# Moving the first attention block's q, k and v work ahead of the gate phase, and computing the gate log in place

## The chip, the cores and the metric

The kernel runs on the 8 cores of one Trainium2 chip. Each core computes one batch element, with all weights for itself, and nothing is exchanged between cores. The metric is the device time in microseconds (us) of the slowest core. The engines of a core are named as in the profile: PE (TensorE, matmuls and transposes) with PEld (its weight loads), DVE (VectorE), ACT (ScalarE), POOL (GpSimd), SP (SyncE). Each works through its own list of instructions strictly in order; they meet through semaphores.

## What is computed

A decoder layer: RMSNorm, one wide input projection, sliding-window attention with rotary embedding, chunked gated linear attention, two output projections merged by gates, a final projection with residual and RMSNorm. Cut to what matters here:

```python
h = rms_norm(x, norm_w)
proj = h @ w_in             # a_q a_k a_v a_gate | b_q b_k b_v b_gate b_low | m_a m_b
q = rope(a_q, positions); k = rope(a_k, positions); v = a_v
o_a = sliding_window_attention(q, k, v, sinks) * silu(a_gate)
y_a = o_a @ w_a_proj

gk = b_low @ b_gate_up + b_gate_bias            # rank 16 -> 512
log_a = log_sigmoid(gk) / 16
b = cumsum(log_a) within chunks                 # feeds the linear attention
...
merged = sigmoid(m_a) * y_a + sigmoid(m_b) * y_b
out = rms_norm(x + merged @ w_out, final_norm_w)
```

## The kernel before

Each core has 2048 tokens in 16 blocks of 128, in two halves of 8 blocks (`H` = 0, 1). A helper `Prog.op` appends every instruction to the list of its engine, in the order of the Python program, and works out its waits from the tiles it reads and writes (`R_FS[0]` and so on). So the order of the source is the order on each engine. Only PE leaves out waits on itself; the other engines also wait for their own earlier writes.

The first half goes through these stages, the second through the same from the attention on:

1. Norm (`p1_head`, `p1_tail`): x is loaded, normalised and transposed into `hT`, block by block.
2. `emit_rope_tables`: ten DVE steps over `FS[0]`, `FS[1]`, `FS[2]` and two Sin activations fill `sin_t` and `cos_t`.
3. `emit_phase2` (L811): the gate phase. POOL sets `FS[3]` (`blT`) to one; two groups of 8 bf16 matmuls (L817) make `b_low`, each copied by DVE (L821); then for each of 8 blocks an fp32 matmul with `gup` (L830), on ACT Exp (L832) and Ln (L834), an fp32 matmul with a triangle for the running sum (L842), an ACT copy to `b_all` (L844), and four two-column fp32 products for the chunk decay (L851). Exp wrote a half of `FS[0]` (`fe`), Ln a half of `FS[1]` (`fl`); even and odd blocks use the two halves.
4. Attention setup of block 0, `a_stage1_all` (L615): `a_qproj` (16 bf16 matmuls 128x512, L376), `a_rope_q` (three DVE steps L460, L464, L466 into `FS[0]` and `FS[1]`, a POOL add L468 into `HS[0]`), `a_kv` (8 matmuls into `tp5`, then DVE), `a_gate` (16 matmuls, Tanh L501 into `FS[2]`, DVE L503), `a_mproj` (16 matmuls, Tanh L511), and `a_qkT` (8 transposes of `HS[0]`, an ACT copy L392, two transposes of `kdup` L522 and L523, an ACT copy L525).
5. The attention loop over 8 blocks. Its first steps are `a_scores(0, 0)` (L549), `a_qproj` of block 1, `a_pv(0, 0)` (L589).
6. The linear attention loop, which also norms the second half's x; then the second `emit_phase2`, for the second half; then `c_T`, `c_P`, `c_tail`: the output projection, for which x is loaded again into `FS[0]`, `FS[1]`, `FS[2]` in turn (L779), added by DVE (L792).

Projections alternate between the PSUM tiles `bigA` and `bigB` (`nextbig`). Weights of the first half come through POOL's DMA queue (L333) in the order wlow, q, kv, a_gate, m_a, w_a, issued in the first 15 us, and are stored back as bf16 (L360) for the second half.

The lines of the driver that the change touches:

```python
            if H == 0:
                emit_rope_tables()
            if H == 0:
                emit_phase2()
            ...
            a_stage1_all(0, blk0)
```

Of the kernel before, what the change touches and what calls it, by code (L numbers as in the profile page):

```python
# [11 lines left out]
AF = mybir.ActivationFunctionType  # L12
# [98 lines left out]
def build(dbg=None):  # L111
# [31 lines left out]
    with contextlib.ExitStack() as es:  # L143
# [6 lines left out]
        P = Prog(nc)  # L150
        R = {}

        def res(name):
            if name not in R:
                R[name] = Res(name)
            return R[name]
# [289 lines left out]
        def a_qproj(i):  # L446
            n_, sl = i, i % 2
            tsel = slice(i * 128, (i + 1) * 128)
            bg, Rbg = nextbig()
            Wt, Wr = wt("q")  # L450
            tm_proj(bg, Rbg, hT, tsel, [R_hT[i]], Wt, Wr, 0, 1024)
            return bg, Rbg

        def a_rope_q(n, bg, Rbg):
            q4 = bg[:].rearrange("p (h t j) -> p h t j", t=2, j=32)
            tA4 = FS[0][:].rearrange("p (h t j) -> p h t j", t=2, j=32)
            tB4 = FS[1][:].rearrange("p (h t j) -> p h t j", t=2, j=32)
            cosb = cos_t[:, n, :]
            sinb = sin_t[:, n, :]
            P.op("vector", lambda e: e.tensor_tensor(out=tA4, in0=q4, in1=cosb.unsqueeze(1).unsqueeze(1).to_broadcast([128, 16, 2, 32]), op=ALU.mult),  # L460
                 reads=[Rbg] + ROPE, writes=[R_FS[0]])

            def fn(e):
                e.scalar_tensor_tensor(out=tB4[:, :, 0, :], in0=q4[:, :, 1, :], scalar=-1.0, in1=sinb.unsqueeze(1).to_broadcast([128, 16, 32]),  # L464
                                       op0=ALU.mult, op1=ALU.mult)
                return e.tensor_tensor(out=tB4[:, :, 1, :], in0=q4[:, :, 0, :], in1=sinb.unsqueeze(1).to_broadcast([128, 16, 32]), op=ALU.mult)  # L466
            P.op("vector", fn, reads=[Rbg] + ROPE, writes=[R_FS[1]])
            P.op("gpsimd", lambda e: e.tensor_tensor(out=HS[0][:], in0=FS[0][:], in1=FS[1][:], op=ALU.add),  # L468
                 reads=[R_FS[0], R_FS[1]], writes=[R_HS[0]])

        def a_kv(i, n):
            sl = n % 3
            tsel = slice(i * 128, (i + 1) * 128)
            tm_proj(tp5f, R_tp5, hT, tsel, [R_hT[i]], WKV, R_WKV, 0, 256)
            k4 = tp5f[:, 0:128].rearrange("p (g t j) -> p g t j", t=2, j=32)
            tAk = OGT[:, 0, 0:128].rearrange("p (g t j) -> p g t j", t=2, j=32)
            tBk = OGT[:, 0, 128:256].rearrange("p (g t j) -> p g t j", t=2, j=32)
            cosb = cos_t[:, n, :]
            sinb = sin_t[:, n, :]

            def fn(e):
                e.tensor_tensor(out=tAk, in0=k4, in1=cosb.unsqueeze(1).unsqueeze(1).to_broadcast([128, 2, 2, 32]), op=ALU.mult)
                e.scalar_tensor_tensor(out=tBk[:, :, 0, :], in0=k4[:, :, 1, :], scalar=-1.0, in1=sinb.unsqueeze(1).to_broadcast([128, 2, 32]),
                                       op0=ALU.mult, op1=ALU.mult)
                e.tensor_tensor(out=tBk[:, :, 1, :], in0=k4[:, :, 0, :], in1=sinb.unsqueeze(1).to_broadcast([128, 2, 32]), op=ALU.mult)
                return e.tensor_copy(out=vaug[sl][:, :, 0:64], in_=tp5f[:, 128:256].rearrange("p (g d) -> p g d", d=64))
            P.op("vector", fn, reads=[R_tp5] + ROPE, writes=[R_OGT[0], R_vaug[sl]])

            def fn(e):
                a_ = OGT[:, 0, 0:128].rearrange("p (g d) -> p g d", d=64)  # L490
                b_ = OGT[:, 0, 128:256].rearrange("p (g d) -> p g d", d=64)
                e.tensor_tensor(out=kdup[:, :, 0, :], in0=a_, in1=b_, op=ALU.add)
                return e.tensor_tensor(out=kdup[:, :, 1, :], in0=a_, in1=b_, op=ALU.add)
            P.op("vector", fn, reads=[R_OGT[0]], writes=[R_kdup])
# [120 lines left out]
        def a_stage1_all(i, n):  # L615
            bg, Rbg = a_qproj(i)
            a_rope_q(n, bg, Rbg)
            a_kv(i, n)
            a_gate(i)
            a_mproj(i)  # L620
            a_qkT(i, n)
# [189 lines left out]
        def emit_phase2():  # L811
            P.op("gpsimd", lambda e: e.memset(FS[3][0:32, :], 1.0), writes=[R_FS[3]])
            for t in range(BPH * 128 // 512):
                def fn(e, t=t):
                    last = None
                    for c in range(8):
                        last = e.matmul(pk4[0:16, 0:512], lhsT=wlow[:, c, :], rhs=hT[:, c, t * 512:(t + 1) * 512],  # L817
                                        start=(c == 0), stop=(c == 7))
                    return last
                P.op("tensor", fn, reads=R_hT[t * 4:(t + 1) * 4] + [res("wlow")], writes=[R_pk4])  # L820
                P.op("vector", (lambda t: lambda e: e.tensor_copy(out=blT[0:16, t * 512:(t + 1) * 512], in_=pk4[0:16, 0:512]))(t),  # L821
                     reads=[R_pk4], writes=[R_blT])
            def p2_x(i):
                pg = ps6 if i % 2 == 0 else ps7
                Rpg = R_ps6 if i % 2 == 0 else R_ps7
                fe = FS[0][:, 0:512] if i % 2 == 0 else FS[0][:, 512:1024]
                fl = FS[1][:, 0:512] if i % 2 == 0 else FS[1][:, 512:1024]
                Rfe = res(f"fe{i % 2}")
                Rfl = res(f"fl{i % 2}")
                P.op("tensor", lambda e: e.matmul(pg[:, 0:512], lhsT=blT[0:17, i * 128:(i + 1) * 128], rhs=gup_sb[0:17, :], start=True, stop=True),  # L830
                     reads=[R_blT, res("gup")], writes=[Rpg])
                P.op("scalar", lambda e: e.activation(out=fe, in_=pg[:, 0:512], func=AF.Exp, scale=-1.0),  # L832
                     reads=[Rpg], writes=[Rfe, R_FS[0]])
                P.op("scalar", lambda e: e.activation(out=fl, in_=fe, func=AF.Ln, bias=1.0),  # L834
                     reads=[Rfe], writes=[Rfl, R_FS[1]])

            def p2_y(i):
                pg = ps6 if i % 2 == 0 else ps7
                Rpg = R_ps6 if i % 2 == 0 else R_ps7
                fl = FS[1][:, 0:512] if i % 2 == 0 else FS[1][:, 512:1024]  # L840
                Rfl = res(f"fl{i % 2}")
                P.op("tensor", lambda e: e.matmul(pg[:, 0:512], lhsT=triL[:], rhs=fl, start=True, stop=True),  # L842
                     reads=[Rfl] + CONSTS, writes=[Rpg])
                P.op("scalar", lambda e: e.activation(out=b_all[:, i, :], in_=pg[:, 0:512], func=AF.Copy),  # L844
                     reads=[Rpg], writes=[R_b[i]])

                def fn(e):
                    last = None
                    for h in range(4):
                        cc = (i * 4 + h) * 2  # L850
                        last = e.matmul(pk4[:, cc:cc + 2], lhsT=fl[:, h * 128:(h + 1) * 128], rhs=triL[:, 126:128],  # L851
                                        start=True, stop=True)
                    return last
                P.op("tensor", fn, reads=[Rfl] + CONSTS, writes=[R_pk4])

            for k_ in range(2):
                for nm_, RF in (("fe", R_FS[0]), ("fl", R_FS[1])):
                    r_ = res(f"{nm_}{k_}")
                    r_.w = RF.w
                    r_.r = dict(RF.r)  # L860
            p2_x(0)
            for i in range(BPH):
                if i + 1 < BPH:
                    p2_x(i + 1)
                p2_y(i)
            for k_ in range(2):
                for nm_, RF in (("fe", R_FS[0]), ("fl", R_FS[1])):
                    for c_, v_ in res(f"{nm_}{k_}").r.items():
                        RF.r[c_] = max(RF.r.get(c_, 0), v_)
            P.op("scalar", lambda e: e.activation(out=decay[:], in_=pk4[:, 0:BPH * 8].rearrange("p (m two) -> p m two", two=2)[:, :, 1],  # L870
                                                  func=AF.Exp),
                 reads=[R_pk4], writes=[R_decay])
# [3 lines left out]
        for H in range(NHALF):  # L876
# [14 lines left out]
            if H == 0:  # L891
                emit_rope_tables()
            if H == 0:
                emit_phase2()
            if dbg == "p2":
                dump_and_finish(); done = True; break

            a_stage1_all(0, blk0)
            for i in range(BPH):
                n = blk0 + i  # L900
                nxt = i + 1 < BPH
# [169 lines left out]
```

How the kernel before makes its waits and increments, by code:

```python
                def body(e):  # L97
                    for waits, fn, sem, step in self.lists[ename]:
                        for s, v in waits:
                            e.wait_ge(s, v)
                        if fn is not None:
                            fn(e).then_inc(sem, step)
```

## Time and profile before

| | us |
|---|---|
| median of two timed runs (983.24 and 986.28) | 984.76 |
| the profiled execution | 980.65 |
| its span, slowest core (core 1) | 979.3 |
| span of the other cores | 970.2 to 979.0 |
| PE busy in the span | 812.3 (83%) |
| DVE, ACT, POOL busy | 442.7, 376.7, 269.7 |
| PE share of the chain that ended last | 57% |
| first gate phase, L817 to the last L851 | 48.9 to 101.2 |

### The profile page before, as it was taken

How to read it: one execution, taken by the hardware profiler on the slowest of the kernel's cores; microseconds unless marked ns; L12 is line 12 of the kernel's file. 1: busy time of each engine (PE TensorE's matmuls, PEld its weight loads, DVE VectorE, ACT ScalarE, POOL GpSimd, SP SyncE). 2: the span in 40 equal slices, each digit the busy share in tenths (PEclk: the TensorE clock that was granted, in tenths of full speed). 3: DMA queues.
4: the chain of work that ended last, by engine and by line, in shares of the span. 5: the costliest groups of instructions: out<-in, count | busy, mean ns of one | idle time of the engine just before them, and what ended most of it. 6: DMA issues, size and time to landing. Idle time of an engine off the chain costs nothing.

```text
span 979.3 us, 13828 instructions; the slowest of 8 cores (970.2 to 979.3 us)
## 1 busy us (share of the span) xinstructions
PE 812.3 (83%) x4952; PEld 417.8 (43%) x4952; DVE 442.7 (45%) x725; ACT 376.7 (38%) x588; POOL 269.7 (28%) x211
## 2 busy tenths in 40 slices
PE   0289979999939999996699957999997999999693
PEld 0135444545414444443255423455553444544251
DVE  1310267776723444445100444767765444454243
ACT  2543233443423444444232522444343343443253
POOL 5000023222403454546200001222221445455100
PEclk9975799999978999998755998999999999999797
DMA  9999202600198119005901660000024200002045
GB/s 194 242 197 200 99 1 38 158 2 1 24 156 144 44 44 361 27 22 162 259 30 65 235 194 24 1 2 1 2 90 169 87 1 1 1 1 86 22 151 172
DMA packets 24837, 90.77 MB, mean 93 GB/s; under 512 B 3121, under 2 KB 4273, under 8 KB 20930
## 3 DMA queue, kind: packets, MB, share of 16 engines
q1 hardware_dynamic: 12114, 68.36, 20.7%
q0 software_dynamic: 12656, 21.53, 14.8%
q8 instruction: 40, 0.66, 0.3%
q14 instruction: 27, 0.22, 0.1%
HBM read 82.05 MB, written 29.36 MB: 114 GB/s over the span
## 4 chain that ended last, share of the span: by engine, by line
PE 57%; DMA 13%; DVE 10%; issue 9%; ACT 6%; POOL 3%; SPq 0%; DVEq 0%; ACTq 0%; POOLq 0%
PE bigA L376 22%; PE bigB L376 16%; DMA out<-fs 4%; PE ps L842 3%; DMA ws<-w_in 3%; DMA fs<-x 3%; PE tp L385 3%; PE ps L830 3%; PE pk L851 2%; DVE p_sb L571 2%; DVE oa L726 2%; DMA ws<-w_b 1%; PE tp L376 1%; ACT fs L501 1%; ACT fTo L392 1%
## 5 line engine op out<-in xcount | busy, mean ns | idle before, releaser
L376 PE MATMUL bigA<-ws,hT 128*128 128x512 bf16 x1024 | 245.6, 395 | 13.8 <-DMA ws<-w_in 7.5
L376 PE MATMUL bigB<-ws,hT 128*128 128x512 bf16 x768 | 177.4, 385 | 7.7 <-DMA ws<-w_in 5.2
L376 PEld LDWEIGHTS bigA<-ws,hT 128*128 128x128 bf16 x1024 | 101.0, 102 | 133.1 <-issue 33.4
L468 POOL TENSOR_TENSOR hs<-fs 128x1024 bf16<-128x1024 f32 x16 | 37.6, 2348 | 278.8 <-DVE fs L466 197.9
L376 PEld LDWEIGHTS bigB<-ws,hT 128*128 128x128 bf16 x768 | 73.6, 99 | 91.9 <-issue 12.9
L571 DVE TENSOR_TENSOR p_sb<-p_sb,mask 128x512 bf16<-128x512 bf16 x120 | 89.7, 787 | 16.0 <-ACT p_sb L565 16.0
L601 POOL TENSOR_TENSOR oa<-ogt,sg 128x256 bf16<-128x256 f32 x64 | 45.9, 717 | 184.3 <-DVE ogt L598 184.3
L565 ACT ACTIVATE p_sb<-ps 128x1024 bf16<-128x1024 f32 x60 | 61.5, 1025 | 80.9 <-PE ps L549 72.5
L376 PE MATMUL bigB<-ws,fTo 128*128 128x512 bf16 x384 | 86.8, 379 | 4.1 <-DVE fs L659 1.9
L385 PE MATMUL tp<-ident,hs 128*128 128x128 bf16 x320 | 28.6, 241 | 40.9 <-ACT hT L392 22.9
L376 PEld LDWEIGHTS bigB<-ws,fTo 128*128 128x128 bf16 x384 | 37.1, 98 | 47.6 <-issue 6.2
L752 POOL TENSOR_TENSOR ga<-fs,ga 128x1024 bf16<-128x1024 f32 x16 | 34.0, 2126 | 75.0 <-DVE fs L750 75.0
L392 ACT ACTIVATE fTq<-tp 128x1024 bf16<-128x1024 bf16 x48 | 48.9, 1018 | 15.0 <-PE tp L385 14.8
L392 ACT ACTIVATE fTo<-tp 128x1024 bf16<-128x1024 bf16 x32 | 32.8, 1024 | 54.6 <-PE tp L385 54.6
L661 POOL TENSOR_TENSOR sg<-fs,bnw_bc 128x1024 bf16<-128x1024 f32 x16 | 37.5, 2347 | 45.2 <-DVE fs L659 45.2
L693 ACT ACTIVATE oa<-ps 128x256 bf16<-128x256 f32 x64 | 24.6, 384 | 63.1 <-PE ps L689 57.6
L460 DVE TENSOR_TENSOR fs<-bigA,cos_t 128x1024 f32<-128x1024 f32 x14 | 17.1, 1223 | 64.5 <-PE bigA L376 64.5
L589 PE MATMUL pk<-vaug,p_sb 128*128 128x65 bf16 x496 | 25.8, 195 | 23.0 <-DVE p_sb L571 17.3
L718 POOL TENSOR_TENSOR S_b<-fs,decay 128x1024 bf16<-128x1024 f32 x15 | 43.1, 2873 | 0.0
L385 PEld LDWEIGHTS tp<-ident,hs 128*128 128x128 bf16 x320 | 22.5, 108 | 45.2 <-issue 43.0
L385 PE MATMUL tp<-ident,oa 128*128 128x128 bf16 x256 | 20.3, 224 | 22.3 <-DVE oa L726 10.2
L851 PEld LDWEIGHTS pk<-triL,fs 128*128 128x128 f32 x128 | 31.3, 334 | 16.5 <-issue 16.5
(152 smaller groups left out, 1122.8 us busy)
## 6 DMA issues: line engine op xcount, KB each, us to landing
fs<-x SPq DMA_DIRECT2D x32, 512.0 KB, 4.6
ws<-w_in POOLq DMA_DIRECT2D x14, 1024.0 KB, 29.9
out<-fs SPq DMA_DIRECT2D x16, 512.0 KB, 4.8
ws<-w_a POOLq DMA_DIRECT2D x2, 1024.0 KB, 85.9
wscr_q<-ws SPq DMA_DIRECT2D x1, 2048.0 KB, 14.7
wscr_ga<-ws SPq DMA_DIRECT2D x1, 2048.0 KB, 15.3
wscr_ma<-ws SPq DMA_DIRECT2D x1, 2048.0 KB, 14.8
wscr_wa<-ws SPq DMA_DIRECT2D x1, 2048.0 KB, 6.8
```

What stands on the lines that cost most here:

```text
L376: last = e.matmul(ps_tile[:, j0:j0 + w_], lhsT=lhs[:, c, lhs_sel], rhs=Wt[:, c, wcol0 + j0:wcol0 + j0 + w_], start=(c == 0), stop=(c == 7))
L385: last = e.transpose(out=tp5[:, chunk0 + k, :], in_=src[:, k * 128:(k + 1) * 128], identity=ident[:])
L392: P.op("scalar", lambda e: e.activation(out=o_, in_=tp5[:, chunk0:chunk0 + nchunks, :], func=AF.Copy), reads=[R_tp5], writes=list(dst_res))
L468: P.op("gpsimd", lambda e: e.tensor_tensor(out=HS[0][:], in0=FS[0][:], in1=FS[1][:], op=ALU.add), reads=[R_FS[0], R_FS[1]], writes=[R_HS[0]])
L565: P.op("scalar", lambda e: e.activation(out=p_sb[u][:], in_=S5, func=AF.Exp, scale=0.125), reads=[R_ps6, R_ps7], writes=[R_psb[u]])
L571: last = e.tensor_tensor(out=p_sb[u][:, par, :, :, :], in0=p_sb[u][:, par, :, :, :], in1=mask2[:].unsqueeze(2).to_broadcast([128, 2, 2, 12 ...
L601: P.op("gpsimd", lambda e: e.tensor_tensor(out=OA[sl][:, qd * 256:(qd + 1) * 256], in0=OGT[:, u, :], in1=SG[sl][:, qd * 256:(qd + 1) * 256 ...
L661: P.op("gpsimd", lambda e: e.tensor_tensor(out=SG[i % 2][:].rearrange("p (h v) -> p h v", h=4), in0=FS[0][:].rearrange("p (h v) -> p h v", ...
L718: return e.tensor_tensor(out=S_b[:], in0=FS[2][:].rearrange("p (h v) -> p h v", h=4), in1=dcb, op=ALU.mult)
L752: P.op("gpsimd", lambda e: e.tensor_tensor(out=ga[:, i, :], in0=FS[1][:], in1=ga[:, i, :], op=ALU.add), reads=[R_FS[1], R_ga[i]], writes=[ ...
L830: P.op("tensor", lambda e: e.matmul(pg[:, 0:512], lhsT=blT[0:17, i * 128:(i + 1) * 128], rhs=gup_sb[0:17, :], start=True, stop=True), read ...
L851: last = e.matmul(pk4[:, cc:cc + 2], lhsT=fl[:, h * 128:(h + 1) * 128], rhs=triL[:, 126:128], start=True, stop=True)
```

## The change

Three things. In the gate phase the log is computed in place: Exp writes a half of `FS[2]` and Ln overwrites it there, so `FS[0]` and `FS[1]` are no longer used by it; the bookkeeping names one tile per parity (`fl0`, `fl1`) in place of two. In the first half, `a_qproj`, `a_rope_q`, `a_kv` and `a_qkT` of block 0 stand ahead of `emit_phase2`. `a_gate` and `a_mproj` of block 0 stay behind it. The second half still calls `a_stage1_all`; its gate phase has only the in-place form.

```diff
             def p2_x(i):
...
-                fe = FS[0][:, 0:512] if i % 2 == 0 else FS[0][:, 512:1024]
-                fl = FS[1][:, 0:512] if i % 2 == 0 else FS[1][:, 512:1024]
-                Rfe = res(f"fe{i % 2}")
+                fl = FS[2][:, 0:512] if i % 2 == 0 else FS[2][:, 512:1024]
                 Rfl = res(f"fl{i % 2}")
...
-                P.op("scalar", lambda e: e.activation(out=fe, in_=pg[:, 0:512], func=AF.Exp, scale=-1.0),
-                     reads=[Rpg], writes=[Rfe, R_FS[0]])
-                P.op("scalar", lambda e: e.activation(out=fl, in_=fe, func=AF.Ln, bias=1.0),
-                     reads=[Rfe], writes=[Rfl, R_FS[1]])
+                P.op("scalar", lambda e: e.activation(out=fl, in_=pg[:, 0:512], func=AF.Exp, scale=-1.0),
+                     reads=[Rpg], writes=[Rfl, R_FS[2]])
+                P.op("scalar", lambda e: e.activation(out=fl, in_=fl, func=AF.Ln, bias=1.0),
+                     reads=[Rfl], writes=[Rfl, R_FS[2]])
...
             if H == 0:
+                bg0, Rbg0 = a_qproj(0)
+                a_rope_q(0, bg0, Rbg0)
+                a_kv(0, 0)
+                a_qkT(0, 0)
                 emit_phase2()
...
-            a_stage1_all(0, blk0)
+            if H == 0:
+                a_gate(0)
+                a_mproj(0)
+            else:
+                a_stage1_all(0, blk0)
```

## Rows read from the trace of the kernel before

**Rows 1.** Spans of two cores: us from first to last instruction, mean granted clock.

```profile
core 1: 979.3 us, clock 0.914
core 5: 977.8 us, clock 0.909
```

**Rows 2.** Core 1, timeline of the first gate phase's head: start, duration, engine, line.

```profile
48.93 3.58 PE L817 MATMUL pk<-hT,wlow 128*16 128x512 bf16 x8
...
53.24 0.67 DVE L821 COPY fs<-pk 16x512 f32<-16x512 f32 x1
...
54.06 3.41 PE L817 MATMUL pk<-hT,wlow 128*16 128x512 bf16 x8 [1.55 <-DVE fs L821]
...
55.23 0.61 ACT L322 ACTIVATE cos_t<-fs 128x512 f32<-128x512 f32 x1
...
57.64 0.68 DVE L821 COPY fs<-pk 16x512 f32<-16x512 f32 x1 [3.73 <-PE pk L817]
```

**Rows 3.** Core 1, timeline of the gate phase's body: two Exps, a block apart.

```profile
66.86 0.60 ACT L832 ACTIVATE fs<-ps 128x512 f32<-128x512 f32 x1 [2.90 <-PE ps L830]
...
72.36 0.60 ACT L832 ACTIVATE fs<-ps 128x512 f32<-128x512 f32 x1 [2.90 <-PE ps L830]
```

**Rows 4.** Core 1, timeline from the gate phase's end into the attention loop.

```profile
101.04 5.53 PE L376 MATMUL bigA<-ws,hT 128*128 128x512 bf16 x16
...
106.75 1.23 DVE L460 TENSOR_TENSOR fs<-bigA,cos_t 128x1024 f32<-128x1024 f32 x1 [48.43 <-PE bigA L376]
...
109.38 2.34 POOL L468 TENSOR_TENSOR hs<-fs 128x1024 bf16<-128x1024 f32 x1 [93.58 <-DVE fs L466]
...
110.74 3.62 PE L376 MATMUL bigA<-ws,hT 128*128 128x512 bf16 x16
...
113.47 1.22 DVE L503 SCALAR_TENSOR_TENSOR sg<-fs,bigB 128x1024 bf16<-128x1024 f32 x1 [1.40 <-ACT fs L501]
...
114.19 0.61 PE L385 MATMUL tp<-ident,hs 128*128 128x128 bf16 x8
...
115.37 1.02 ACT L392 ACTIVATE fTq<-tp 128x1024 bf16<-128x1024 bf16 x1
...
116.53 0.22 PE L522 MATMUL tp<-ident,kdup 128*128 128x128 bf16 x1 [1.73 <-ACT fTq L392]
...
117.43 0.29 PE L549 MATMUL ps<-fTq,kT 64*128 64x128 bf16 x4 [0.62 <-ACT kT L525]
117.65 5.31 PE L376 MATMUL bigB<-ws,hT 128*128 128x512 bf16 x16
...
129.84 1.01 PE L385 MATMUL tp<-ident,hs 128*128 128x128 bf16 x8
```

**Rows 5.** Core 5, timeline: the projection of block 1 after the first scores.

```profile
115.96 3.63 PE L376 MATMUL bigB<-ws,hT 128*128 128x512 bf16 x16
```

**Rows 6.** Core 1 by stretch: span, each engine's busy us (instructions), granted clock, DMA share, GB/s.

```profile
64.00:72.00 8.00, 8.00 (x18) 4.13 (x18) 0.00 (x0) 1.82 (x3) 0.00 (x0) 0.50 1.11 279
...
484.00:485.00 1.00, 0.37 (x2) 0.00 (x0) 0.45 (x1) 0.00 (x0) 0.00 (x0) 1.00 1.00 307
...
496.00:504.00 8.00, 8.00 (x23) 4.92 (x21) 0.00 (x0) 2.84 (x5) 0.00 (x0) 0.50 0.00 0
```

**Rows 7.** Core 1, timeline around the second gate phase and the output projection's start.

```profile
476.11 1.89 PE L817 MATMUL pk<-hT,wlow 128*16 128x512 bf16 x8
...
523.99 6.32 SPq L779 DMA_DIRECT2D fs<-x  x3
...
537.48 1.22 DVE L792 SCALAR_TENSOR_TENSOR fs<-bigA,fs 128x1024 f32<-128x1024 f32 x1 [52.26 <-PE bigA L376]
```

**Rows 8.** Core 1, loads: issue of the kv weights, their landing, store of q's weights.

```profile
8.90 1.50 POOL L333 DMA_DIRECT2D wkv<-w_in x2
...
DMA to landing us min/median/max: 26.9/34.0/41.0
...
L360 SPq DMA_DIRECT2D wscr_q<-ws x1: 326/326/326, 37.3 to 37.3; - x1
```

**Rows 9.** Core 1, a later wait of PE for weights (total, times, longest), and their issue.

```profile
PE bigA L376 <- DMA ws<-w_in: 7.5, 1, 7.5
...
262.51 4.52 POOL L333 DMA_DIRECT2D ws<-w_in  x6
```

More of the change, by code:

```diff
@@ L839, in p2_y @@
                 Rpg = R_ps6 if i % 2 == 0 else R_ps7
-                fl = FS[1][:, 0:512] if i % 2 == 0 else FS[1][:, 512:1024]
+                fl = FS[2][:, 0:512] if i % 2 == 0 else FS[2][:, 512:1024]
                 Rfl = res(f"fl{i % 2}")
@@ L856, in emit_phase2 @@
             for k_ in range(2):
[L857 to L860, printed above, removed]
+                r_ = res(f"fl{k_}")
+                r_.w = R_FS[2].w
+                r_.r = dict(R_FS[2].r)
             p2_x(0)
@@ L866, in emit_phase2 @@
             for k_ in range(2):
-                for nm_, RF in (("fe", R_FS[0]), ("fl", R_FS[1])):
-                    for c_, v_ in res(f"{nm_}{k_}").r.items():
-                        RF.r[c_] = max(RF.r.get(c_, 0), v_)
+                for c_, v_ in res(f"fl{k_}").r.items():
+                    R_FS[2].r[c_] = max(R_FS[2].r.get(c_, 0), v_)
             P.op("scalar", lambda e: e.activation(out=decay[:], in_=pk4[:, 0:BPH * 8].rearrange("p (m two) -> p m two", two=2)[:, :, 1],
```

## The prediction

> **What bounds the kernel now.** I read the spans of the cores first: the slowest is core 1, and core 5 ends 1.5 us earlier [rows 1]. Then the table by stretches: in the body of the gate phase PE is busy 8.00 of 8.00 us, at a granted clock of 0.50, the lower of its two levels (1.2 GHz) [rows 6]. Then the timeline there. ACT, which is the other half of this phase, sat idle 2.90 us before every Exp, waiting for PE, and the Exps come 5.50 us apart [rows 3]: PE sets the pace, with two fp32 matmuls and the two-column products per block, eight blocks one after the other. Last I read the timeline ahead of the phase and behind it, since the change moves work across it.
>
> Ahead of it PE is not the bound. It starts the first low-rank group at 48.93. DVE is then still on the rope tables and copies that group only at 53.24; the second group runs from 54.06, and its copy from 57.64 [rows 2]. PE idles through parts of this stretch. Behind the phase PE is busy again: a projection from 101.04, k and v, gate and merge projections up to 114.19, transposes, and the first scores at 117.43 [rows 4]. In that stretch the chain from the q projection through rope (DVE), the add (POOL) and the transposes lies in the shadow of the gate and merge projections: POOL's add ends at 109.38 + 2.34 = 111.72, and PE turns to the transposes only at 114.19 [rows 4].
>
> **The change part by part.**
>
> *The hoisted q and kv projections* cost PE nothing where they go, if their weights are there. The q weights had landed by 37.3, since their store went off then; the kv weights were issued by 8.90 + 1.50 = 10.4 and the later of the two landed after 41.0 us, so by 51.4 at the latest [rows 8]. PE comes free for the q projection at 48.93. From the low level one costs 101.04 to 106.57, some 5.5 us [rows 4], so it ends at about 54.5. Even wholly at the low level it would take twice the full-level 3.45 (110.74 to 114.19) [rows 4], and end at 55.8. The cos table is only there at 55.23 + 0.61 = 55.84 [rows 2], so rope can't start earlier either way. The cover is the wait for the tables, and it holds at both ends.
>
> *The hoisted rope and transposes* are another matter, because the transposes stand on PE's list ahead of the gate phase's first matmul, and PE works in order. What covers them before (gate and merge projections) stays behind the phase. Step by step from the tables: rope starts at about 55.95; from the first rope step to POOL's add is 109.38 - 106.75 = 2.63; the add takes 2.34, so `HS[0]` is there at 60.92 [rows 4]. About 0.14 later (the lag from an ACT copy's end at 116.39 to the k transposes at 116.53) PE does eight transposes. They cost 0.61 at the full level and 1.01 at the low one [rows 4]; PE has then idled some 5 us, and I take 1.01, as on the row at 129.84: 62.07. The ACT copy takes 1.02, from about 62.17 to 63.19. The k transposes follow 0.14 later, since they write the tile that ACT was reading, and cost about 0.3. So the first low-rank group starts at about 63.6 where it started at 48.93: **+14.7 us**.
>
> Behind the waiting transposes on PE stands the whole gate phase, and ACT and DVE wait for that. POOL's clearing of `FS[3]` now stands behind the add, which ends at 60.92; the memset is only needed by the first copy near 67, so it costs nothing. If it took more than 6 us it would.
>
> *The first copy* was held by the tables: the group ends at 48.93 + 3.58 = 52.51 and the copy starts 0.73 later, while the second one starts 0.17 after its group's end at 57.47 [rows 2]. In the new order the tables are long done: **-0.6**.
>
> *The phase itself* keeps its instructions. In place, Exp of the next block waits for nothing new: the half it overwrites was last read by matmuls that stand on PE ahead of the one it waits for anyway, and ACT has 2.90 us of idle time per block [rows 3]. What the shared `FS[2]` adds is ACT waiting for its own previous instruction, between nothing and some 0.2 us, once, inside that slack. I take 0. If the slack were gone, it would be 8 x 0.2 = 1.6.
>
> *Behind the phase* the first half now has only gate and merge projection. The gate one pays the climb of the clock that the q projection paid before, about 5.5, the other 3.45: 9.0 us until the scores, where it was 117.43 - 101.04 = 16.4 [rows 4]. **-7.4**.
>
> *The next q projection* costs 5.31 on core 1 and 3.63 on core 5 [rows 4, 5]: on core 1 the clock had fallen in the gaps around the transposes. In the new order no gap comes before it, so core 1 wins **-1.7**, core 5 nothing. It writes the PSUM tile of the gate projection, which DVE frees at 113.47 + 1.22 = 114.69, 3.95 after the merge projection's start at 110.74; merge projection and scores now take 3.45 + 0.2, so it waits **+0.3**.
>
> *The second gate phase* has `FS[0]` and `FS[1]` free, so two of the three x loads that go off from 523.99 can go some 45 us earlier. Their reader at 537.48 had waited for PE, not for them [rows 7]: **0**, and no loss, as the blocks' own loads stand in the same order.
>
> Sum for core 1: 14.7 - 0.6 - 7.4 - 1.7 + 0.3 = +5.3; for core 5: +7.0. The spans become 979.3 + 5.3 = 984.6 and 977.8 + 7.0 = 984.8 [rows 1], so the slowest core ends 5.5 us later. The profiled execution's 980.65 would be 986.2. It lies 4.1 under the median of the two timed runs (984.76); the mean of all three executions shown is 983.4, and I forecast 983.4 + 5.5 = **988.9 us**, about 0.6% slower.
>
> The bounds of the parts not shown: if both low-rank groups ran at the full level (1.89 [rows 7] for 3.58 and 3.41) and the transposes too, 1.7 + 1.5 + 0.4 = 3.6 less, so +1.9. If the second projection kept its low clock, the ACT waits counted in full and the gate projection ran wholly at the low level (6.9 for 5.5): 1.7 + 1.6 + 1.4 = 4.7 more, so +10.2. I take the middle since the level in the low-rank groups was low on core 1 in the same place, after a like idle time.
>
> **The rivals.**
>
> *A. The gate phase runs at the full clock (other side).* A dense projection now stands ahead of it, and PE could enter it at 2.4 GHz and stay there. PE's 5.50 us per block [rows 3] would go to about 2.75, with ACT's three passes of 0.6 just fitting: -22 over eight blocks, so 983.4 + 5.5 - 22 = 967. It decides from 0.7 us per block on. Against it speaks the second gate phase, which is entered after dense projections: its low-rank group ran at 1.89, the clock still stood at 1.00 at 484 to 485, and in 496 to 504 it was 0.50 with PE busy 8.00 of 8.00 [rows 6, 7]. And in the new order PE idles some 5 us between the projection and the transposes. The Trainium skill, page "TensorE: Matmul & The Clock Gate", Part 1, says that the clock is throttled by default and that activity releases it, on how busy PE has been. By that rule a phase in which PE never rests should be at the full level, and the time would be that of rival A. This trace disagrees: 0.50 at 100% busy. I give it 6 in 100.
>
> *B. The delay is swallowed later.* PE waits up to 7.5 us for weights at the start of the linear attention [rows 9]. If those loads landed at a fixed time, the wait would shrink by the delay, and the time would be 983.4, within 2 either way. Against: the loads are issued at 262.51, when the attention loop gives their buffers free, so they move with the delay. 14 in 100, with the case that the low-rank groups speed up (+1.9) in it.
>
> *C. The delay is larger, +8 to +12 (992 to 995).* The extra lows of the clock above, or a kv load that lands after 55 on a core. For: the landing at 51.4 leaves only some 3 us. Against: it needs several or a slow DMA. 14 in 100.
>
> *D. The hoist hides itself and gains.* The 7.4 and 1.7 us that leave the far side would be the whole effect if PE could go on with the gate phase while rope runs. It can't: its list is in order, and the transposes stand first. It would give 983.4 - 9 = 974; 3 in 100.
>
> **How the numbers follow.** The forecast (+3 to +8, 986 to 992) has 63 in 100. The range of 8 in 10 takes in B below and most of C above: 981.5 to 995. A and D lie outside below. About 2% is what a measurement of this kernel can tell from no change; that is 20 us, and only A can reach it on one side and nothing on the other but a mishap: faster 0.04, within 2% 0.93, slower 0.03.
>
> **What the profile after would show.** Right: the q projection at about 49, a PE idle time of some 5 us before the L385 transposes at about 61, released by POOL L468; first L817 at 63 to 64; Exps 5.50 apart at a clock of 0.50; first scores about 9 after the gate phase's end and the next q projection at 3.6. Wrong: L817 before 60, Exps under 5 us apart, or a first projection of the linear attention that starts no later than before.

## The result, and the profile after

The changed kernel takes 990.96 us (median), the kernel before in the same comparison 982.61. The ratio is **1.0075**, 95% interval 1.0056 to 1.0094: 5.5 to 9.2 us slower. The ratio leaves out the executions in which the cores of one half of the chip ran at a lower clock than the others (4 of the changed kernel's 13), which the medians include. The profiled execution of the changed kernel took 991.29; its slowest core is core 1, as before.

Spans of that core and of core 5, as in [rows 1]:

```profile
core 1: 989.8 us, clock 0.909
...
core 5: 975.7 us, clock 0.906
```

Core 5 is shorter than before and core 1 is 10.5 longer, so one core of one execution says little. From the start to the second gate phase's first matmul, the mean over the eight cores is 473.6 us before and 480.6 after: +7.0. From there to the end it is 502.2 and 502.3. The whole cost lies ahead of the second gate phase, and nearly all ahead of the attention loop: from the norm stage's end to the first `a_pv` the mean is 72.5 before and 78.7 after (48.93 to 122.80 and 51.79 to 129.48 on core 1).

Timeline of the changed kernel's core 1 (start, duration, engine, line), the head of the stretch, against [rows 2]. In this execution the norm stage ended 2.9 us later than before:

```profile
51.79 5.53 PE L376 MATMUL bigA<-ws,hT 128*128 128x512 bf16 x16
...
57.16 1.04 PE L376 MATMUL tp<-wkv,hT 128*128 128x256 bf16 x8
...
58.23 0.61 ACT L322 ACTIVATE cos_t<-fs 128x512 f32<-128x512 f32 x1
...
58.94 1.22 DVE L460 TENSOR_TENSOR fs<-bigA,cos_t 128x1024 f32<-128x1024 f32 x1 [2.62 <-ACT cos_t L322]
...
61.57 2.34 POOL L468 TENSOR_TENSOR hs<-fs 128x1024 bf16<-128x1024 f32 x1 [46.73 <-DVE fs L466]
...
64.16 1.01 PE L385 MATMUL tp<-ident,hs 128*128 128x128 bf16 x8 [5.96 <-POOL hs L468]
...
66.74 3.14 PE L817 MATMUL pk<-hT,wlow 128*16 128x512 bf16 x8
...
70.06 0.68 DVE L821 COPY fs<-pk 16x512 f32<-16x512 f32 x1 [5.80 <-PE pk L817]
70.89 1.89 PE L817 MATMUL pk<-hT,wlow 128*16 128x512 bf16 x8 [1.00 <-DVE fs L821]
```

The line to see is L385: PE stood still for 5.96 us, and what ended it was POOL's add. The gate phase's first matmul, which needs nothing of rope, starts at 66.74. It could have started at 51.79, where the q projection stands now: 14.95 us.

The body and the way out, same columns, against [rows 3, 4]:

```profile
80.06 2.07 PE L828 MATMUL ps<-gup_sb,fs 17*128 17x512 f32 x2
...
82.28 0.60 ACT L830 ACTIVATE fs<-ps 128x512 f32<-128x512 f32 x1 [2.95 <-PE ps L828]
...
87.78 0.60 ACT L830 ACTIVATE fs<-ps 128x512 f32<-128x512 f32 x1 [2.95 <-PE ps L828]
...
116.41 5.63 PE L376 MATMUL bigB<-ws,hT 128*128 128x512 bf16 x16
...
121.87 3.62 PE L376 MATMUL bigA<-ws,hT 128*128 128x512 bf16 x16
...
125.42 0.28 PE L549 MATMUL ps<-fTq,kT 64*128 64x128 bf16 x4
...
126.03 3.61 PE L376 MATMUL bigB<-ws,hT 128*128 128x512 bf16 x16 [0.32 <-DVE sg L503]
```

The Exps are 5.50 apart, as before, and a pair of fp32 matmul records takes 2.07. The scores come 9.0 after the phase, and the next projection runs at the full level. By stretch (span, busy us of each engine, granted clock, DMA share, GB/s), against [rows 6]:

```profile
60.00:64.00 4.00, 0.00 (x0) 0.00 (x0) 3.90 (x9) 0.35 (x2) 2.43 (x2) 0.81 1.06 137
...
74.00:76.00 2.00, 1.83 (x4) 0.51 (x4) 0.00 (x0) 0.78 (x2) 0.00 (x0) 1.00 0.99 369
...
80.00:88.00 8.00, 8.00 (x16) 3.94 (x17) 0.00 (x0) 2.04 (x4) 0.00 (x0) 0.50 1.05 161
```

PE has nothing in 60 to 64. The phase is entered at 1.00 and stands at 0.50 from about 76 on.

### The profile page after: what moved, and what is told of

Its sections match the earlier page's. It is cut to its first block, busy times and chain, and to the rows that moved or that the text cites. A ratio compares the mean times of both kernels' runs of the same rounds, so it can differ in the third digit from the quotient of the medians.

```text
span 989.8 us, 13843 instructions; the slowest of 8 cores (975.7 to 989.8 us)
## 1 busy us (share of the span) xinstructions
PE 814.3 (82%) x4952; PEld 418.3 (42%) x4952; DVE 443.3 (45%) x725; ACT 376.9 (38%) x588; POOL 269.6 (27%) x211
## 4 chain that ended last, share of the span: by engine, by line
PE 56%; DMA 13%; DVE 10%; issue 10%; ACT 6%; POOL 3%; SPq 1%; DVEq 0%; ACTq 0%; POOLq 0%
PE bigA L376 21%; PE bigB L376 16%; DMA out<-fs 4%; PE ps L840 3%; DMA ws<-w_in 3%; DMA fs<-x 3%; PE tp L385 3%; PE ps L828 3%; PE pk L849 2%; DVE p_sb L571 2%; DMA ws<-w_b 2%; DVE oa L726 2%; DMA fnw_bc<-fnorm_w 1%; ACT fs L501 1%; ACT fTo L392 1%
## 5 line engine op out<-in xcount | busy, mean ns | idle before, releaser
L385 PE MATMUL tp<-ident,hs 128*128 128x128 bf16 x320 | 29.0, 244 | 49.9 <-ACT hT L392 23.1
L385 PEld LDWEIGHTS tp<-ident,hs 128*128 128x128 bf16 x320 | 22.8, 109 | 54.2 <-issue 52.2
L385 PE MATMUL tp<-ident,oa 128*128 128x128 bf16 x256 | 20.3, 224 | 22.3 <-DVE oa L726 10.2
L750 DVE SCALAR_TENSOR_TENSOR fs<-tm,bigB 128x1024 f32<-128x1024 bf16 x10 | 12.2, 1221 | 57.7 <-PE bigB L376 57.7
```

The lines of the kernel that those rows point to most:

```text
L385: last = e.transpose(out=tp5[:, chunk0 + k, :], in_=src[:, k * 128:(k + 1) * 128], identity=ident[:])
```

## The experiments

Each is compared with the kernel before, run beside it.

**1. The two parts alone.** Theory: the hoist costs, by the transposes that wait at the head of PE's list. Rival: the in-place log.

`e1_inplace_only` is the diff without its last two hunks:

```diff
             if H == 0:
-                bg0, Rbg0 = a_qproj(0)
-                a_rope_q(0, bg0, Rbg0)
-                a_kv(0, 0)
-                a_qkT(0, 0)
                 emit_phase2()
...
+            a_stage1_all(0, blk0)
```

> The kernel before with the in-place log alone (Exp and Ln both in FS[2]), nothing hoisted. Theory (the delay comes from the hoisted transposes that stand on PE's list ahead of the gate phase): ratio to before 1.000, between 0.998 and 1.002; Exps 5.50 us apart as before; the two x loads near 524 go off some 45 us earlier and change nothing. Rival 1 (the in-place log costs it, through ACT waiting for itself or through FS[2]): about 1.007, and Exps more than 5.5 us apart in both gate phases.

Measured: ratio 1.0004 (0.9986 to 1.0022). Nothing, as expected.

`e2_hoist_only` has those two hunks alone, with Exp in `FS[0]` and Ln in `FS[1]`.

> The kernel before with the hoist alone; Exp and Ln keep FS[0] and FS[1]. Theory: the whole of the change's delay, ratio 1.0075 (1.005 to 1.010), with the first low-rank group (L817) some 14.7 us after the end of the norm stage instead of at once. Rival 1 (the in-place log): 1.000 to 1.002. A third reading, that FS[0] and FS[1] shared with rope hold back the first Exp, would give more than the change itself, above 1.010; I expect no such wait, since POOL has read both tiles some 14 us before the first Exp.

Measured: 1.0065 (1.0043 to 1.0087), the change's delay within the intervals. Its slowest core shows the same wait (timeline of PE, core 5):

```profile
53.34 1.04 PE L376 MATMUL tp<-wkv,hT 128*128 128x256 bf16 x8
60.77 1.01 PE L385 MATMUL tp<-ident,hs 128*128 128x128 bf16 x8 [6.39 <-POOL hs L468]
...
63.34 3.58 PE L817 MATMUL pk<-hT,wlow 128*16 128x512 bf16 x8
```

So the hoist is the whole of it within the intervals, and it doesn't need the in-place log.

**2. The wait taken away.** `e3_transposes_behind` moves only the transposes:

```diff
                 a_kv(0, 0)
-                a_qkT(0, 0)
                 emit_phase2()
...
+                a_qT(0, 0)
                 a_gate(0)
+                a_kT(0, 0)
                 a_mproj(0)
```

> The changed kernel, but the transposes of q and k stand behind the gate phase (q transposes ahead of the gate projection, k transposes ahead of the merge projection); q and kv projections, rope and the add stay hoisted. Theory: PE starts L817 about 6.3 us after the norm stage's end instead of 15. But DVE's list (rope, k and v) and POOL's (the add, then the clearing of FS[3]) hold the first copy until about 13 us after it, so the fp32 matmuls start about 18.5 after it (before: 9.6, change: 22 to 23.5). Sum against before: +8.8 ahead of the phase, -6.3 behind it, -1.4 to 0 at the next projection: about +1 to +3 us, ratio 1.001 to 1.003. If the wait of PE for the transposes were not what costs the time (rival 2: the moved projections or the clock cost it), the ratio stays at 1.0075.

Measured: 1.002 (1.0004 to 1.0036), as expected: most of the delay goes with the transposes. The fp32 matmuls start 18.4 us after the norm stage's end on the mean of the cores, where 18.5 was expected. What is left is the other two lists (timeline, core 1):

```profile
54.76 1.89 PE L817 MATMUL pk<-hT,wlow 128*16 128x512 bf16 x8
...
59.17 2.34 POOL L468 TENSOR_TENSOR hs<-fs 128x1024 bf16<-128x1024 f32 x1 [44.32 <-DVE fs L466]
...
61.45 0.94 POOL L812 MEMSET fs<- 32x1024 f32 x1
61.58 0.28 DVE L493 TENSOR_TENSOR kdup<-ogt 128x128 bf16<-128x128 f32 x1
...
62.50 0.68 DVE L821 COPY fs<-pk 16x512 f32<-16x512 f32 x1 [0.64 <-POOL fs L812]
63.32 3.57 PE L817 MATMUL pk<-hT,wlow 128*16 128x512 bf16 x8 [6.66 <-DVE fs L821]
```

The group ends at 56.65 and its copy comes at 62.50. Most of that is DVE's own list: rope, k and v stand ahead of the copy, and keep DVE busy from 56.54 to 61.86. The last 0.64 is a wait for POOL's clearing, which stood behind the add.

**3. The same work in another order.** `e4_lowrank_first` lets the low-rank part go first on every list:

```diff
-        def emit_phase2():
+        def emit_phase2(mid=None, late=None):
...
                      reads=[R_pk4], writes=[R_blT])
+                if t == 0 and mid is not None:
+                    mid()
+            if late is not None:
+                late()
...
+                def mid():
+                    q0["bg"] = a_qproj(0)
+
+                def late():
+                    a_rope_q(0, *q0["bg"])
+                    a_kv(0, 0)
+                emit_phase2(mid, late)
...
+                a_qT(0, 0)
                 a_gate(0)
+                a_kT(0, 0)
                 a_mproj(0)
```

> The same work hoisted in another order: clearing of FS[3] first; first low-rank group, its copy, q projection, second low-rank group, its copy, then rope and k, v, then the rest of the gate phase; the q transposes ahead of the gate projection, the k transposes ahead of the merge projection. No list holds a waiting instruction ahead of the gate phase, and the q and kv projections run while DVE copies. Theory: fp32 matmuls start 11 to 13.5 us after the norm stage's end (before: 9.6), -6.3 behind the phase, -1.4 to 0 at the next projection: -2.5 to -6 us against before, ratio 0.994 to 0.9975, some 11 us below the change. Rival 2 (a hoisted projection costs by itself): no better than before, 1.000 or more.

Measured: **0.9907** (0.9888 to 0.9926), better than expected. On the slowest core (timeline, core 3):

```profile
52.75 3.36 PE L817 MATMUL pk<-hT,wlow 128*16 128x512 bf16 x8
...
56.04 3.63 PE L376 MATMUL bigA<-ws,hT 128*128 128x512 bf16 x16
...
59.60 1.89 PE L817 MATMUL pk<-hT,wlow 128*16 128x512 bf16 x8
...
61.43 1.05 PE L376 MATMUL tp<-wkv,hT 128*128 128x256 bf16 x8
```

PE has no gap. The first group brings the clock up, so the q projection takes 3.6 and not 5.5, and the second group 1.9. The norm stage's end to the first `a_pv` takes 65.4 on the mean of the cores (before: 72.5). It is better than expected in part because the fp32 matmuls start 9.8 us after the norm stage's end on that mean, and not 11 to 13.5. By the stage table below it is worth -6.6 us in the profiled execution; the ratio says -9.1 (-11.0 to -7.3). The cores' mean over the executions behind the ratio lies in between (968.2 against 976.2, -8.0), so some of the ratio's figure may be the slowest core's luck. Moving a projection is no cost in itself, and the hoist's idea is sound.

**4. Does a dense entry hold the clock?** `e5_dense_before_phase` fills PE's wait in the changed kernel; the two added projections are work that the result doesn't use:

```diff
                 a_kv(0, 0)
+                a_qproj(1)
+                a_qproj(3)
                 a_qkT(0, 0)
                 emit_phase2()
```

> The changed kernel with two more q projections (of blocks 1 and 3, results not used) between the kv projection and the hoisted transposes, so that PE works through the wait and enters the gate phase from dense matmuls. Theory (the wait of PE for the add is what costs, and the clock in the phase does not depend on what stood ahead of it): the wait is now covered and the two projections are free but for about 1 us; both low-rank groups run at 1.9 us in place of 3.1 and 1.9; the granted clock falls to 0.50 within some us of the phase's start and the Exps come 5.50 us apart; ratio to before 1.004 to 1.009, level with the change. Rival A (a dense projection just ahead carries the full clock through the phase): 2.75 to 3.5 us per block, ratio 0.985 to 0.992.

Measured: 1.0055 (1.0037 to 1.0073), level with the change. By stretch, core 1 (columns as above):

```profile
68.00:70.00 2.00, 1.75 (x4) 0.66 (x4) 0.00 (x0) 0.51 (x1) 0.00 (x0) 1.00 1.01 372
70.00:72.00 2.00, 1.24 (x3) 0.56 (x3) 0.00 (x0) 1.72 (x4) 0.00 (x0) 0.78 1.15 333
...
76.00:84.00 8.00, 8.00 (x18) 4.15 (x17) 0.00 (x0) 3.11 (x6) 0.00 (x0) 0.50 1.03 148
```

The phase (first fp32 matmul at 68.25) is entered at 1.00 and falls to 0.50 all the same. Rival A is out in the form that the prediction gave it.

**5. Dense work between.** `e6_second_phase_mixed` is the changed kernel with the first half's output projection inside the second gate phase:

```diff
...
+            if inter is not None:
+                c_T(0, 0, True)
+                c_T(0, 1, True)
             for i in range(BPH):
+                if inter is not None:
+                    c_P(0, i)
                 if i + 1 < BPH:
                     p2_x(i + 1)
+                if inter is not None and i + 2 < BPH:
+                    c_T(0, i + 2, True, False)
                 p2_y(i)
+                if inter is not None:
+                    c_tail(0, i, True)
+                    if i + 2 < BPH:
+                        c_x(0, i + 2)
...
```

(`c_x` is the load of x, now through `FS[0]` and `FS[1]` in turn; `c_T` transposes, `c_P` projects, `c_tail` adds x and norms.)

> The changed kernel with the second gate phase mixed into the output projection of the first half, block by block (a projection of 16 bf16 matmuls, the next block's gate matmul, transposes, this block's sums); x goes through FS[0] and FS[1] only, which the in-place log leaves free. It asks whether dense bf16 matmuls in between keep the clock up for the fp32 ones. If they do: 3.5 + 0.5 + 2.75 = about 6.7 us per block in place of 5.5 + 4.0 = 9.5, some -22 us in all against the change, ratio to before about 0.985. If the fp32 work pulls the clock down for the bf16 matmuls too: 6.8 + 1.0 + 5.5 = 13.3 us per block, +30 us against the change, ratio about 1.04. If the clock alternates, in between: 1.005 to 1.02.

Measured: **0.9766** (0.9737 to 0.9794), better than expected. Timeline of its core 5, one block:

```profile
521.22 3.61 PE L376 MATMUL bigB<-ws,fTq 128*128 128x512 bf16 x16
...
524.76 1.12 PE L835 MATMUL ps<-gup_sb,fs 17*128 17x512 f32 x2
...
526.27 1.08 PE L847 MATMUL ps<-fs,triL 128*128 128x512 f32 x2
...
528.00 3.61 PE L376 MATMUL bigA<-ws,fTq 128*128 128x512 bf16 x16
```

Its clock, by stretch:

```profile
496.00:500.00 4.00, 1.47 (x10) 1.14 (x11) 0.00 (x0) 2.73 (x4) 0.00 (x0) 0.50 0.99 417
...
510.00:520.00 10.00, 10.00 (x54) 4.87 (x53) 4.92 (x4) 5.00 (x11) 0.00 (x0) 1.00 0.41 142
520.00:530.00 10.00, 10.00 (x56) 5.38 (x55) 2.49 (x2) 7.29 (x14) 0.00 (x0) 1.00 0.45 131
```

A block takes 6.78 us with its projection in it, and the fp32 matmuls take about half of what they took (1.12 against 2.07). The clock is at 0.50 when the mix begins, rises with the first projection (499.33 to 504.49) and then stays at 1.00 to the end of the mix, on every core.

The clock isn't the whole gain. By the stage table below the mix is worth 27.3 us against the changed kernel, where 22 were expected. In the plain output projection PE also waited for DVE (core 1 of the changed kernel, waits of PE from 484 to 602: total, times, longest):

```profile
PE bigB L376 <- DVE fs L792: 5.8, 2, 4.3
```

In the mix, which gives DVE 6.78 us a block in place of 3.9, that wait is gone. On the mean of the cores PE's idle time from the second gate phase to the second half's first scores falls from 19.7 to 12.8 us. That is some 7 of the 27.3; the other 20 is near the 22 expected of the clock.

Here the in-place log is of use: it leaves two buffers to x. No run tried the mix without it.

**6. A step too far, and why.** `e7_lowrank_in_norm` is e4 with the first group and its copy put behind block 3's transposes:

```diff
                     p1_tail(H, i)
+                    if i == 3:
+                        emit_lowrank((0,))
...
```

> The mended order of the run e4_lowrank_first, and the first low-rank group and its copy moved further, into the norm stage behind block 3's transposes, where PE waits for x. Theory (only what stands in PE's list between the norm stage's end and the phase's body counts): the second group starts at the norm stage's end, then the q and kv projections; the body starts some 8 us after the norm stage's end, about 2 us earlier than in e4; ratio to before 0.988 (0.985 to 0.991). Rival: the group delays the norm stage's transposes by its 3.4 us, and nothing is won against e4 (0.991 or more).

Measured: 1.0039 (1.0015 to 1.0063), 13 us worse than e4. The number is in the rival's range (0.991 or more), but not by the rival's mechanism, a delay of 3.4 us: the norm stage ends 10.0 us later than in e4 on the mean of the cores. Timeline, core 5:

```profile
32.62 12.65 SPq L421 DMA_DIRECT2D fs<-x  x2
...
39.28 3.54 PE L818 MATMUL pk<-hT,wlow 128*16 128x512 bf16 x8 [2.97 <-ACT hT L392]
...
43.00 0.68 DVE L822 COPY fs<-pk 16x512 f32<-16x512 f32 x1 [10.45 <-PE pk L818]
43.60 3.65 DVE L441 SCALAR_TENSOR_TENSOR hs<-fs,small,normw_bc 128x1024 bf16<-128x1024 f32 x3
...
60.95 3.57 PE L818 MATMUL pk<-hT,wlow 128*16 128x512 bf16 x8 [1.26 <-ACT hT L392]
```

DVE waits 10.45 us for the group. Behind its copy stand three norm steps (the x3), which free the x buffers; so the last x load goes off at 45, and the norm stage ends at 60.95, where it ended at 51.90 in e4. It is the change's own fault again, on another list.

`e9_lowrank_early_mix` (on top of e8, below) keeps the matmuls there and puts the copy behind the norm stage, ahead of the rope tables:

```diff
                     p1_tail(H, i)
+                    if i == 3:
+                        emit_low0()
...
             for t in range(BPH * 128 // 512):
+                if mid is not None and t == 0:
+                    P.op("vector", lambda e: e.tensor_copy(out=blT[0:16, 0:512], in_=pk4[0:16, 0:512]),
+                         reads=[R_pk4], writes=[R_blT])
+                    emit_rope_tables()
+                    continue
```

> As e8_order_and_mix, and the first low-rank group's matmuls stand in the norm stage behind block 3's transposes, but this time their copy stands behind the norm stage on DVE's list, ahead of the rope tables. Theory for the loss of e7_lowrank_in_norm (the copy waited on DVE's list for PE and so held back the norm of the next blocks, and with it the release of the x buffers and the last x loads): here the last x load goes off at 34 to 36 again and the norm stage ends at about 49, and the gate phase's body starts 2 to 4 us earlier than in e8: ratio to e8 0.996 to 0.998, to before about 0.957. Rival (PE's 3.5 us in the norm stage delay it themselves): the norm stage again ends near 60, ratio about 12 us above e8, 0.972.

Measured: 0.9667 (0.9649 to 0.9685). Its last x load goes off at 34.6 (timeline, core 4, which is also the slowest):

```profile
30.54 4.04 SPq L421 DMA_DIRECT2D fs<-x  x2
...
50.29 3.57 PE L838 MATMUL pk<-hT,wlow 128*16 128x512 bf16 x8 [1.37 <-ACT hT L392]
```

So the cause of e7's loss is confirmed: with the copy moved off that place, the norm stage ends at 49.0 on the mean of the cores, and at 59.6 in e7. The gain over e8 that I expected did not come. On the mean of the cores the fp32 matmuls start 1.2 us earlier than in e8 (57.5 against 58.7) and the first `a_pv` comes 0.4 earlier: in e8 the second group filled a wait for DVE's copy, so there was little left to win. The phase then takes 0.8 us longer, and the clock goes with that: the granted clock stood at 0.50 for 44.4 us on all eight cores of e9, but in e8 for 44.4 us on four and 41.0 on the other four, which took 54.6 us from the first fp32 matmul to the first `a_pv` where the rest took 56.2. Why it stood low for longer stays open.

**7. Together.** `e8_order_and_mix` is e4 and e6 in one.

> The mended order of e4_lowrank_first at the first gate phase and the mixed second phase of e6_second_phase_mixed together. If the two effects are separate: e4 gave 0.9907 against before, e6 gave 0.9766 against before with the change's hoist in it (1.0075), so about -0.031 for the mix; together 0.960 (0.956 to 0.964), some 944 us. If they share a part of the gain (a wait further on that takes it back), above 0.967.

Measured: 0.9654 (0.9634 to 0.9674). Just above the range. Mean over the cores of the stages' lengths, us, from the traces:

| | start to second gate phase | from there to the second half's first scores | rest |
|---|---|---|---|
| before | 473.6 | 117.4 | 384.9 |
| changed | 480.6 | 116.9 | 385.4 |
| e4 | 467.0 | 117.5 | 384.7 |
| e6 | 480.7 | 89.6 | 384.1 |
| e8 | 466.8 | 88.6 | 384.7 |
| e10 | 452.9 | 89.8 | 385.3 |

By stages the effects do add: -6.8 and -28.8 here, -6.6 in e4 and -27.8 in e6. My expectation had added ratios of the slowest core, and e4's ratio stands 2.5 us above its stages.

`e10_both_phases_mixed` is e8 with the first phase mixed as well, a half of a projection (8 matmuls) behind each block:

```diff
...
                 p2_y(i)
+                if pieces is not None:
+                    pieces(i)
...
```

(Behind blocks 0 and 1 the gate projection, 2 and 3 q of block 1, 4 k and v of block 1, 5 and 6 the merge projection.)

> As e8_order_and_mix, and the first gate phase is mixed too: behind each of its blocks half a projection of 8 bf16 matmuls (gate, q of block 1, k and v of block 1, merge), work that stood behind the phase before. The theory from e6 (fp32 matmuls run at the full clock as long as dense bf16 matmuls come in between): 2.75 + 1.7 = 4.5 us per block where 5.5 stood, with 6 halves of 1.7 us less behind the phase: -8 to -18 us against e8, ratio to before 0.942 to 0.952. If half a projection per block is too little to hold the clock: 5.5 + 3.4 = 8.9 per block, +15 us against e8, ratio about 0.975.

Measured: **0.9556** (0.9536 to 0.9576), 937.2 us: the best here. Against e8's 947.1 us that is -9.9, near the small end of what was expected, and the ratio is above the 0.942 to 0.952 expected. Timeline of the slowest core (5), then its clock by stretch:

```profile
65.65 3.57 PE L376 MATMUL bigB<-ws,hT 128*128 128x512 bf16 x8 [1.63 <-DMA ws<-w_in]
...
81.44 1.89 PE L376 MATMUL bigA<-ws,hT 128*128 128x512 bf16 x8
...
86.19 1.89 PE L376 MATMUL bigA<-ws,hT 128*128 128x512 bf16 x8
...
94.92 3.27 PE L376 MATMUL bigB<-ws,hT 128*128 128x512 bf16 x8 [0.16 <-DVE sg L950]
```

```profile
72.00:76.00 4.00, 4.00 (x14) 2.46 (x13) 0.00 (x0) 1.23 (x2) 0.00 (x0) 0.50 0.98 290
...
84.00:88.00 4.00, 4.00 (x20) 1.98 (x18) 0.00 (x0) 1.72 (x3) 0.00 (x0) 1.00 1.02 147
...
96.00:98.00 2.00, 2.00 (x6) 0.46 (x3) 0.00 (x0) 0.40 (x1) 0.00 (x0) 0.50 0.95 324
```

At the full level a block with its half takes 86.19 - 81.44 = 4.75 us, where a block alone took 5.50. Two things kept this core from that. Until some 78 its clock stood at 0.50: the gate weights were late (1.63 of waiting), and the climb took two halves. And the clock fell again behind block 4, whose piece (k and v, 1.03 us) is the smallest; the next half took 3.27.

The second fall is on cores 1 and 5 alone, the two slowest. The late climb is on cores 0, 1, 5 and 7, the four on which PE waited for the gate weights: their first `a_pv` comes at 105.5 to 109.0, and at 99.2 to 102.9 on the others.

## Why the prediction was right

The time moved as forecast, and near the size: 5.5 us slower forecast, 7.4 (5.5 to 9.2) measured. The prediction took 20 us as what a measurement can tell from no change; the interval here is about 2 us to either side, so the delay is clear of noise. Step by step, on core 1:

- The hoisted projections are covered by the rope tables: right. The q projection ended at 57.3 and rope began at 58.94, released by ACT's cos table.
- The transposes hold PE's list: right. +14.7 was forecast, 14.95 measured; the wait of "some 5 us" is 5.96. That this wait, and not the projections or the log, is the cause is shown by e1, e2 and e3.
- The first copy no longer waits for the tables: right. It starts 0.18 after its group, where it was 0.73.
- The phase itself keeps its 5.50 us per block: right, with the in-place log as well (e1).
- Behind the phase 9.0 us until the scores: right, to the tenth. The next projection at 3.61 with 0.32 of waiting for `bigB`: right.
- The second phase: the first of the early x loads goes off at 485 and not at 524, and nothing follows; the stage from there takes 116.9 against 117.4.
- Core 1 then lost only 3.8 us and not 5.3 up to `a_pv` (77.69 against 73.87), as its second low-rank group ran at the full level this time, 1.89 against 3.41. That was the lower bound of this term in the prediction.
- Over the cores the loss is 6.1, the middle of the 5.3 and 7.0 that were worked out for the two kinds of core, and before the change four of the eight were of each kind (5.37 or 3.69 us from the first scores to the first `a_pv`). It isn't a sum of errors that cancel. Term by term the means are +14.9 up to the first low-rank group (forecast 14.7), -1.0 from there to the fp32 matmuls (-0.6), -7.3 from there to the scores (-7.4), and -0.5 up to `a_pv` (-1.4 and +0.3 for the two kinds).

What was probably too small is the last step, from cores to the time; 5.5 lies at the lower end of the interval. The mean over the cores rose by 7.0, and I carried 5.5 over, the distance between the slowest core before (979.3, of the cheap kind) and the slowest after (984.8). Which core is the slowest isn't fixed from run to run, so the mean of the kinds, 6.2, would have been the better carry.

Of the rivals, D came true for another kernel, not for this one: where the transposes don't stand first, the hoist does give its gain (forecast 974, e4 took 975.7). The parts differ a little: on the mean of the cores e4 wins 7.5 us behind the start of the phase (D: 7.4) and 0.6 at the next projection (1.7, on core 1), and pays 0.9 ahead of it. The argument against rival A held: an entry at full clock doesn't last (e5). Its own price, 967, also lies only 16 us under 983.4, so it would not have reached the 20 us that the prediction's last step gives it. The full clock could be had all the same, in a form I had not considered, with projections between the blocks (e6). B, the delay swallowed at the weights' wait, did not happen: core 1 alone would suggest a little of it (6.3 us in the changed kernel, 7.5 before [rows 9]), but on the mean of the cores that wait is 6.3 after and 6.2 before, and the stretch from the first `a_pv` to the second gate phase takes 353.4 us where it took 353.0.

## What to carry to other kernels

Work that is hoisted takes its waits along. Before moving a chain ahead of a phase, ask for each engine's list what now stands first and what it waits for: here PE (transposes), in e3 DVE (rope, k and v ahead of the first copy) and a little POOL (the clearing behind the add), and in e7 DVE again (a copy ahead of the norm steps) each held up work that needed nothing of the chain. Move the producers early, and leave the step that waits for them where other work covers it. And when a phase keeps one engine fully busy at a low clock, try to mix it with dense work, and not only to make it start sooner: in this kernel that was worth some four times the reordering (28.8 us against 6.8 in e8), about a quarter of it by waits for DVE that went away.

## What the runs showed of the hardware

A phase of fp32 matmuls, with PE busy 8.00 of 8.00 us, sat at a granted clock of 0.50 (1.2 GHz) for some 40 us, also when entered at 1.00 (e5, and the second phase of the kernel before on six of its eight cores). The ends of matmuls are modelled, so "busy" here means that no gap stands between the records.

The same fp32 matmuls with a 16-matmul bf16 projection between the blocks ran at 1.00 once the first projection had run: one fp32 matmul (two records) took 1.12 us in place of 2.07, and phase and projection together took 6.78 us a block in place of 5.50 and 3.9. With half a projection per block the clock came up too (4.75 us a block), on half the cores after the first half and on the others after the second, and on two cores it fell again for some 3 us behind the block with only k and v.

In the fp32 phase taken alone the clock did not rise, though PE was busy 8.00 of 8.00 us; with bf16 projections between the blocks it did. What it is in them that makes the difference was not tried apart.

The Trainium skill ("TensorE: Matmul & The Clock Gate", Part 1) says that activity releases the throttle. These runs agree for the bf16 projections (1.00 in e6 from 504 on), and do not for the fp32 phase taken alone (0.50 at 8.00 of 8.00).
